# Sample attention with the four column groups of TensorE issued in turn

## The diff under test

The page buffers become four, so that four batches stand in SBUF at once. A step g of the keys now is one head of four batches: 16 transposes into four PSUM banks, two of which ScalarE copies and two VectorE, then four score products in the four column groups, then four for the new keys. The values loop over heads, pages and, innermost, the four batches; the new tokens' product has 128 rows instead of 32, and GpSimd zeroes the rows beyond 32 once. Output products, routers and norms are put between these stages in a new order.

```diff
-        page = raw[:, 0:3, :].rearrange("p s (a n) -> p (s a) n", a=4)
-        kt_s, q_blk = raw[:, 3, 0:1024]..., raw[:, 3, 1024:2048]...
+        page = raw[:, 0:4, :].rearrange("p s (a n) -> p (s a) n", a=4)
+        kt_s = [A(A_P, 4, 512), A(A_QT, 4, 512)]
+        q_blk = [k_t[:, t, 0:512].rearrange("p (a n) -> p a n", a=16) for t in range(2)]
...
+        B_NEW, B_SS, B_SV, B_OT = 4, 5, 6, 7
...
 # SyncE, load_pages
-                if s >= 3:
-                    sp.wait_ge(s_kp, H * (s - 2))
+                if s == 3:
+                    sp.wait_ge(s_ust, 32)
+                if s in (4, 8):
+                    sp.wait_ge(s_kp, s)
+                if s == 12:
+                    sp.wait_ge(s_vd, 1)
...
 # SyncE, first expert's weights
-                    sp.wait_ge(s_kp, 2 * NB * H)
+                    sp.wait_ge(s_vd, 2)
...
 # ScalarE (VectorE the same for banks 2 and 3, with s_kd)
-            for m in range(NB * H):
-                act_e.wait_ge(s_kp, m + 1)
-                if m >= 2:
-                    act_e.wait_ge(s_sss, m - 1)
-                act_e.activation(kt_s[:, m % 2, :], ps[:, m % 3, :], ACT.Copy).then_inc(s_kc, 1)
+            def page_t(g):
+                act_e.wait_ge(s_kp, g + 1)
...
+                if g >= 2:
+                    act_e.wait_ge(s_sss, g - 1)
+                for b in range(2):
+                    act_e.activation(kt_s[g % 2][:, b, :], ps[:, b, :], ACT.Copy).then_inc(s_kc, 1)
...
 # VectorE, the order of the work
             sample_softmax(0)
+            o_lo(3)
+            residual(0)
+            for g in range(4, 8):
+                page_t(g)
             sample_softmax(1)
+            residual(1)
             sample_weights(0)
...
+            v.wait_ge(s_vd, 1)
+            o_squares(4)
+            residual(2)
+            o_norm(4)
+            sample_weights(1)
+            v.wait_ge(s_vd, 2)
+            o_squares(5)
...
 # TensorE
-            def page_transposes(m):
+            def page_transposes(g):
+
+                t, h = g // H, g % H
+                if g == 0:
+                    pe.wait_ge(s_sb, 16)
+                for b in range(4):
+                    if h == 0:
+                        pe.wait_ge(s_pg[b], 64 * (t + 1))
+                    if g >= 1:
+                        pe.wait_ge(s_kc if b < 2 else s_kd, 2 * g - 1 + b % 2)
+                    if g == 4 and b == 2:
+                        pe.wait_ge(s_he, 4)
+                    for k in range(PAGES):
+                        last = pe.transpose(ps[:, b, P * k:P * k + P], page[:, PAGES * b + k, P * h:P * h + P], ident)
                 last.then_inc(s_kp, 1)
...
+            def sample_scores(g):
+
+                t, h = g // H, g % H
...
+                pe.wait_ge(s_kc, 2 * g + 2)
+                pe.wait_ge(s_kd, 2 * g + 2)
+                for b in range(4):
+                    pe.matmul(ps[32 * b:32 * b + 32, B_SS + t, :], q_blk[t][:, H * b + h, :], kt_s[g % 2][:, b, :], start=h == 0, stop=h == H - 1,
+                              tile_position=(0, 32 * b))
+                for b in range(4):
+                    last = pe.matmul(ps[32 * b:32 * b + 32, B_NEW, 32 * t:32 * t + 32], q_blk[t][:, H * b + h, :], k_t[:, h, 512:544],
+                                     start=h == 0, stop=h == H - 1, tile_position=(0, 32 * b))
+                last.then_inc(s_sss, 1)
+
+            def sample_group(t):
+                page_transposes(4 * t)
+                for h in range(H):
+                    if h + 1 < H:
+                        page_transposes(4 * t + h + 1)
+                    sample_scores(4 * t + h)
...
+            def sample_values(t):
+
+                pe.wait_ge(s_pe, t + 1)
...
+                for b in range(4):
+                    pe.wait_ge(s_pg[b], 64 * (3 + t))
                 for h in range(H):
...
+                    for k in range(PAGES + 1):
+                        for b in range(4):
+                            x = P_STEP * t + NS * (H * b + h) + 64 * k
+                            v_rows = page[:, PAGES * b + k, P * h:P * h + P] if k < PAGES else v_nat[:, 4, P * h:P * h + P]
+                            last = pe.matmul(ps[32 * b:32 * b + 32, B_SV, P * h:P * h + P], p_cols[:, x:x + 32], v_rows,
+                                             start=k == 0, stop=k == PAGES, tile_position=(0, 32 * b))
+                last.then_inc(s_vd, 1)
...
-            for t in range(2):
-                sample_transposes(t)
-                out_product(t, (0, 1))
-                sample_values(4 * t)
-                out_product(t, (2, 3))
-                for b in range(4 * t + 1, 4 * t + 4):
-                    sample_values(b)
-            o_transposes(4, P)
-            out_product(2)
+            sample_group(0)
+            o_transposes(3, P)
+            out_product(0)
+            sample_group(1)
+            out_product(1)
+            pe.wait_ge(s_ol, 4)
+            sample_transposes(0)
+            sample_values(0)
+            out_product(2)
+            sample_transposes(1)
+            sample_values(1)
+            o_transposes(4, P)
             pe.wait_ge(s_late2, 64)
+            out_product(3, (0,))
             h2_transposes(0)
...
```

More of the change, by code:

```diff
@@ L44 @@
 BUF = 15
+P_STEP = 5 * 64 + 32
 NE = 32
@@ L213, in build @@
         d_t = [raw[:, 1, 1024:1568], raw[:, 2, 0:544]]
-        page = raw[:, 0:3, :].rearrange("p s (a n) -> p (s a) n", a=4)
-        kt_s, q_blk = raw[:, 3, 0:1024].rearrange("p (a n) -> p a n", a=2), raw[:, 3, 1024:2048].rearrange("p (a n) -> p a n", a=32)
+        page = raw[:, 0:4, :].rearrange("p s (a n) -> p (s a) n", a=4)
+        kt_s = [A(A_P, 4, 512), A(A_QT, 4, 512)]
+        q_blk = [k_t[:, t, 0:512].rearrange("p (a n) -> p a n", a=16) for t in range(2)]
         pr = A(A_P, 4, 512)
@@ L218, in build @@
         o_nat, o_sq = A(A_ON, 512), A(A_SQ, 512)
-        s_smp, p_t = A(A_S, 2, 544), A(A_PT, 2, 5, 64)
-        p_cols = A(A_PT, 2 * 5 * 64 + 32)
+        s_smp, p_cols = A(A_S, 2, 544), A(A_PT, 2 * P_STEP)
+        p_t = [p_cols[:, P_STEP * t:P_STEP * t + 5 * 64].rearrange("p (k n) -> p k n", k=5) for t in range(2)]
         h_res, xg = A(A_H, NT, D), A(A_XG, D)
@@ L271, in build @@
         s_os, s_or, s_on, s_ot, s_oh_, s_ol = (sem(n) for n in ("o_squares", "o_root", "o_normed", "o_transposed", "o_hi", "o_lo"))
-        s_pg = [sem(f"pages_loaded{i}") for i in range(3)]
-        s_qb, s_kp, s_kc, s_sss = sem("q_blocks"), sem("pages_used"), sem("page_t_out"), sem("sample_scores")
+        s_pg = [sem(f"pages_loaded{i}") for i in range(4)]
+        s_qb, s_kp, s_sss = sem("q_blocks"), sem("page_groups_transposed"), sem("sample_score_groups")
+        s_kc, s_kd, s_vd = sem("page_t_out_on_scalar"), sem("page_t_out_on_vector"), sem("sample_values_done")
         s_smx, s_se, s_sa, s_ptr, s_pe = (sem(n) for n in ("sample_max", "sample_exp", "sample_weights", "sample_wt", "sample_wt_out"))
@@ L278, in build @@
         s_cum = sem("selections_summed")
-        s_pcz = sem("p_columns_zeroed")
+        s_pcz, s_vz = sem("p_columns_zeroed"), sem("sample_values_zeroed")
         s_late2 = sem("router_inputs_loaded")
@@ L412, in load_pages @@
                     sp.wait_ge(s_po, 4)
-                if s >= 3:
-                    sp.wait_ge(s_kp, H * (s - 2))
+                if s == 3:
[4 more added lines that the diff above has]
+                    sp.wait_ge(s_vd, 1)
                 for n in range(PAGES):
-                    sp.dma_start(page[:, PAGES * (s % 3) + n, :],
-                                 a[cache][0][bass.ds(number[b * PAGES + n], 1)].rearrange("a t h d -> (a t) (h d)")).then_inc(s_pg[s % 3], 16)
+                    sp.dma_start(page[:, PAGES * (s % 4) + n, :],
+                                 a[cache][0][bass.ds(number[b * PAGES + n], 1)].rearrange("a t h d -> (a t) (h d)")).then_inc(s_pg[s % 4], 16)
             for b in range(NB):
@@ L511, in _ @@
             pool.tensor_scalar(lin_bias, lin_bias, 1.0, None, ALU.add).then_inc(s_b1, 1)
+            pool.wait_ge(s_bh, 2)
+            pool.memset(v_nat[:, 4, :], 0.0).then_inc(s_vz, 1)
             pool.wait_ge(s_ze, LAST_UNIT[1])
@@ L526, in _ @@
             store(v_nat, "new_v_prompt", "new_v_sample")
-            pool.wait_ge(s_ust, 32)
-            pool.wait_ge(s_po, 4)
-            pool.memset(q_blk, 0.0).then_inc(s_qb, 1)
+            pool.wait_ge(s_sc, 16)
+            pool.memset(q_blk[0], 0.0)
+            pool.memset(q_blk[1], 0.0).then_inc(s_qb, 1)
             pool.wait_ge(s_a, 16)
@@ L544, in _ @@
             pool.wait_ge(s_qb, 2)
-            pool.wait_ge(s_sss, NB * H)
+            pool.wait_ge(s_sss, 2 * H)
             reload_x(2, s_xr[1])
@@ L551, in _ @@
             pool.dma_start(rw, a["router_w"][0].rearrange("(k p) e -> p k e", p=P)).then_inc(s_late2, 16)
-            pool.wait_ge(s_kp, 2 * NB * H)
+            pool.wait_ge(s_vd, 2)
             reload_x(4, s_xr[2])
@@ L713, in _ @@
```

(170 more changed lines are left out.)

2 lines of the change are left out of this document (removed).

## What the kernel has to compute

```python
k_past = cache_k[l][page_table].reshape(dec_batch, past_len, N_HEADS, QK_HEAD)   # 8, 512, 4, 128
v_past = cache_v[l][page_table].reshape(dec_batch, past_len, N_HEADS, VAL_DIM)
...
def _diff_attn_block(q, qpos, k, v, kpos, slopes, lam):
    s = jnp.einsum('bqhcd,bkhcd->bhcqk', q, k, preferred_element_type=jnp.float32) * (HEAD_DIM ** -0.5)
    dist = (qpos[:, None] - kpos[None, :]).astype(jnp.float32)
    s = s - slopes[None, :, None, None, None] * dist
    s = jnp.where(dist >= 0.0, s, NEG_INF)
    p = jax.nn.softmax(s, axis=-1)
    a = p[:, :, 0] - lam * p[:, :, 1]
    return jnp.einsum('bhqk,bkhe->bqhe', a.astype(v.dtype), v, preferred_element_type=jnp.float32)
...
o = (_rmsnorm(o, subln_g) * (1.0 - lambda_init)).astype(x.dtype).reshape(B, T, N_HEADS * VAL_DIM)
mix = jnp.concatenate([pool_out, o], axis=-1) @ w_out
h = x + mix
ff = _moe(_rmsnorm(h, norm2_g).reshape(B * T, D), router_w, router_b, w1, b1, w2, b2)
```

## Where the time went without the edit

| what | before |
| --- | --- |
| time, median of 3 (lowest to highest) | 1661.49 us (1659.58 to 1664.23) |
| time of the profiled execution | 1662.83 us |
| span of the profiled execution | 1660.5 us |
| PE (TensorE matmul) busy | 1535.7 us, 92% |
| PEld (weight load) busy | 1269.6 us, 76% |
| DVE (VectorE) busy | 1222.4 us, 74% |
| ACT (ScalarE) busy | 1004.4 us, 60% |
| POOL (GpSimd) busy | 430.9 us, 26% |
| HBM traffic over the span | 297 GB/s |
| chain that ended last | PE 88%, DVE 8%, DMA 2%, ACT 2%, issue 1% |

### Its profile

One profiled execution on the slowest core, in us unless ns is written; L12 is line 12 of the kernel. 1 busy time (PEld: TensorE's weight loads), 2 busy tenths in 40 slices (PEclk: granted clock), 3 DMA queues, 4 the chain that ended last, 5 costly groups with the idle time before them and its releaser, 6 DMA issues.

```text
span 1660.5 us, 23481 instructions
## 1 busy us (share of the span) xinstructions
PE 1535.7 (92%) x7948; PEld 1269.6 (76%) x7949; DVE 1222.4 (74%) x1036; ACT 1004.4 (60%) x894; POOL 430.9 (26%) x398
## 2 busy tenths in 40 slices
PE   6998679996799999999999999999999999999970
PEld 6997445886588888888888888888888888888850
DVE  4323941126688888888888888888888888888858
ACT  4333543014467777777677767776777777677732
POOL 1000000001333223322332333234323322332321
PEclk9998689997899999999999999999999999999995
DMA  8333025322789999999999999999999999999936
GB/s 249 110 104 128 1 77 195 127 108 80 290 316 358 342 359 360 362 361 359 353 365 347 359 359 364 364 354 358 352 352 367 357 363 360 361 362 342 353 129 259
DMA packets 93471, 475.97 MB, mean 287 GB/s; under 512 B 14410, under 2 KB 27354, under 8 KB 43665
## 3 DMA queue, kind: packets, MB, share of 16 engines
q1 hardware_dynamic: 81689, 449.85, 72.3%
q0 software_dynamic: 11744, 25.61, 4.1%
HBM read 468.62 MB, written 23.74 MB: 297 GB/s over the span
## 4 chain that ended last, share of the span: by engine, by line
PE 88%; DVE 8%; DMA 2%; ACT 2%; issue 1%; SPq 0%; POOLq 0%; DVEq 0%; ACTq 0%
PE ps L1632 63%; PE ps L1370 10%; PE ps L1611 3%; PE ps L1637 3%; PE ps L1531 2%; DVE arena L1334 2%; PE ps L1507 2%; DVE lo L957 1%; PE ps L1492 1%; PE ps L1605 1%; DVE arena L1056 1%; DVE stats L1060 1%; PE ps L1533 1%; ACT hi L655 1%; DVE arena L1072 0%
## 5 line engine op out<-in xcount | busy, mean ns | idle before, releaser
L957 DVE TENSOR_TENSOR lo<-raw,hi 128x2048 fp32r<-128x2048 f32 x268 | 605.4, 2289 | 135.6 <-ACT hi L655 135.3
L655 ACT ACTIVATE hi<-raw 128x2048 fp32r<-128x2048 f32 x268 | 498.9, 1910 | 68.0 <-PE ps L1632 61.1
L1632 PE MATMUL ps<-hi,t_hi 128*128 128x512 f32 x1536 | 446.5, 399 | 11.5 <-DVE t_lo L1236 5.2
L1632 PE MATMUL ps<-lo,t_hi 128*128 128x512 f32 x1536 | 434.0, 391 | 0.0
L1632 PE MATMUL ps<-hi,t_lo 128*128 128x512 f32 x1536 | 432.9, 390 | 0.0
L1632 PEld LDWEIGHTS ps<-hi,t_hi 128*128 128x128 f32 x1536 | 279.6, 189 | 75.2 <-DVE lo L957 11.4
L1632 PEld LDWEIGHTS ps<-lo,t_hi 128*128 128x128 f32 x1536 | 289.2, 188 | 62.5
L1632 PEld LDWEIGHTS ps<-hi,t_lo 128*128 128x128 f32 x1536 | 289.0, 188 | 61.0
L957 DVE TENSOR_TENSOR lo<-arena,hi 128x2048 fp32r<-128x2048 f32 x128 | 290.2, 2287 | 20.3 <-ACT hi L655 19.3
L655 ACT ACTIVATE hi<-arena 128x2048 fp32r<-128x2048 f32 x128 | 245.5, 1918 | 45.0 <-PE ps L1632 44.1
L592 POOL COPY idx_g<-idx 128x1 uint32 x30 | 68.9, 2298 | 320.6 <-PE ps L1611 320.6
(11 more groups left out here) (225 smaller groups left out, 1370.8 us busy)
## 6 DMA issues: line engine op xcount, KB each, us to landing
raw<-w SPq DMA_DIRECT2D x256, 1024.0 KB, 5.4
arena<-w SPq DMA_DIRECT2D x128, 1024.0 KB, 7.5
raw<-w_in SPq DMA_DIRECT2D x8, 1024.0 KB, 9.1
raw<-cache_k SPq DMA_DIRECT2D x32, 256.0 KB, 3.6
raw<-cache_v SPq DMA_DIRECT2D x32, 256.0 KB, 3.1
raw<-w_out SPq DMA_DIRECT2D x4, 1024.0 KB, 5.0
arena<-expert_rows SPq DMA_DIRECT2D x2, 2048.0 KB, 13.3
hi<-expert_rows SPq DMA_DIRECT2D x2, 2048.0 KB, 22.1
```

The source lines that it names most:

```text
L655: act_e.activation(hi[:, slot, :], raw_at(slot_raw), ACT.Copy).then_inc(s_hi, 1)
L957: v.tensor_tensor(lo[:, slot, :], raw_at(slot_raw), hi[:, slot, :].bitcast(F32), ALU.subtract).then_inc(s_lo, 1)
L1632: last = pe.matmul(ps[:, base_bank + b, :], lhs[l][:, row, :], r[:, ck.slot(j), at:at + 512], start=first_k and kk == 0 and q == 0, stop=F ...
```

## Timing with the edit

The kernel now needs 2.8% less time.

The changed kernel took 1615.33 us (median of 4, 1611.88 to 1617.3) where the kernel before took 1661.24 us beside it (median of 4): a ratio of 0.9719, 95% interval 0.9695 to 0.9744, 2.8% faster. Of 1661.24 us that is 46.7 us (42.5 to 50.7).

A forecast was written before the change was run, and what follows sets the result against it. TensorE was taken as the bound of the rewritten stretch; about 48 us freed, less new waits (6 us page loads, 3 us before each value stage, 3 us copy pipeline), net about 33 us: 1629 us, 8 in 10 between 1615 and 1658.

The forecast's parts named there:

- TensorE bounds the stretch, and what is saved there reaches the end: Sample scores and values: TensorE busy 51.51 of 52 us and all 67 us; net 33 us starts the expert stage earlier.
- The column groups run side by side: Sample scores and values: consecutive products in four column groups overlap, freeing about 48 us with the values and scores.
- The values fall from 42 us to about 16, since each short product has its own weight load: Sample values: 32 heads of 1.32 us fall to about 16 us, not the ideal 10.5, for weight loads.
- The scores fall from 33 us towards 11: Sample scores: products of pages and new keys, 1.04 us per page and head, fall from 33 us towards 11.
- The transposes stay: Sample scores: four transposes per page and head, 0.58 us, remain; no saving was forecast.
- Three sets of page loads expose 2 us each, 6 in all: Page loads: a 4.2 MB set takes 13 us behind an 11.5 us output product; three sets expose 6 us.
- 3 us before each value stage for the rearranged weights, 3 us for the copy pipeline: TensorE waits 3 us before both value stages for VectorE's rearranging; filling the longer copy pipeline costs 3 us more.

## Looking back

### Why the prediction was right in its mechanism and too small in its size

The main cause of the measured 46.7 us is that products in four column groups of TensorE run side by side. With the values alone put back to one column group at a time the kernel lost 26 us of the gain, and with each score product made to end before the next as well it took 1.0006 (0.9996 to 1.0016) times the time before: the gain was gone. That last kernel pays some 3.6 us for waits of its own, so all else in the change is worth about 3 us net there.

- *TensorE bounds the stretch, and what is saved there reaches the end.* Right. The expert stage begins as soon as the stages ahead of it end: its first row transposes start at 364.2 us instead of 417.7, 53.5 us earlier, and the span is 50.5 us shorter.
- *The column groups run side by side.* Right. Four score products of 512 columns take 0.88 us together, as one did before. At the full clock ten records of values in one column group take 1.09 us, and forty records in turn through four groups take 1.09 us as well: a factor of 4.0. The Trainium skill, "TensorEngine Tiling (Array Packing)", section "Key Properties", says that different tiles can execute weight loads and matmuls in parallel. The trace agrees.
- *The values fall from 42 us to about 16, since each short product has its own weight load.* This is the step that failed: the term was mis-sized. They fell to 10.7 us (6.13 and 4.57), and it was as much as that only because the first stage ran its first two heads at a lower clock. There was no cost of the weight loads to see: a record came every 29 ns (4.57 us / 160), although a weight load's own record lasts 110 ns, so the loads overlap as the products do. The term was also short of a second saving that the reasoning on column groups left out: the new tokens' product had 32 rows and now has 128, 96 of them zeros. With 32 rows a head took 1.32 us and with 128 rows 1.09 us, both in one column group at a time; 0.23 us in each of 32 heads make 7.4 of the 42.3 us before. The Trainium skill, "TensorEngine Tiling (Array Packing)", section "Key Properties", says that changing the tiling mode drains TensorE. The 0.23 us for two changes a head agree with it.
- *The scores fall from 33 us towards 11.* Nearly right, also a little small: eight steps of 1.06 us are 8.5 us. Together the two stages gave 31.6 + 24.8 = 56.4 us, where 48 us had been forecast.
- *The transposes stay.* Their number did, but not their cost: sixteen at a stretch instead of four saved 3.4 us (8 x 1.89 against 32 x 0.58), a term that the forecast put at nothing.
- *Three sets of page loads expose 2 us each, 6 in all.* The sum was right and its parts were not. The second set of keys and the second set of values were hidden; the first set of values cost 5.5 us alone. A set (the pages of four batches, 4.2 MB) had been priced at 13 us, from DMA's 319 GB/s when full, but its last load landed 20 us after the first was issued. The price left out what else is loaded then: from 259 to 280 us DMA moved 6.06 MB, 1.85 MB of it inputs of the residual, the norm and the router, which GpSimd issues (262.4 to 266 us) as soon as the last scores are done, among the page loads. At 319 GB/s 6.06 MB would take 19 us, an estimate from those figures. SyncE's own issuing is slow too, 9.7 us for the 16 loads (259.2 to 268.9 us, 0.3 to 1.3 us each); which of the two the wait is owed to was not separated.
- *3 us before each value stage for the rearranged weights, 3 us for the copy pipeline.* Measured: 2.9 us once, the other lay under the wait for pages; 2.2 us for the pipeline. All new waits came to 10.6 us, where 15 us had been allowed, and they replace a wait of 2.2 us for the first copy in the kernel before.
- *Not foreseen.* TensorE's waits in the norm, the router and the choice of experts grew from 8.5 to 11.9 us. The eight copies that build the sample queries, 1.5 us on VectorE's chain of the prompt attention, go to a place where no wait for them shows. The expert stage is 3.0 us longer: it took 1244.0 to 1247.3 us in the six kernels made from the changed one, which keep its order, and 1242.8 us before; one trace of before doesn't settle whether that is the change or the run. The first page transpose comes 5.0 us earlier (228.2 to 223.2 us), but 2.1 us of that lie ahead of the prompt's scores; that point lies between 158.1 and 161.8 us in the changed kernel and those six, and at 160.7 us before, so these 2.1 us are within the spread. Of the other 2.9 us the copies explain 1.5; the rest is open.

So the forecast of 33 us, 1629 us in all, was short by the values, their overlap and the array's shape together (5.3 us too little, the largest single term), by the scores (2.5 us), by the transposes (3.4 us) and by waits priced 4 us too high.

### What to carry to other kernels

Products that are narrower than the array and stand in a row should be looked at for their column group: if consecutive ones go to different groups, four take the time of one, down to 29 ns a record here, and the order of the loops decides it, not the number of accumulators. Keep all of them in one shape of the array, even where that means multiplying rows of zeros: with one column group at a time it saved 0.23 us of 1.32 us a head (with the groups in turn it was not run). When TensorE gets four times faster in a stage, look at what feeds it, and at which other loads are issued at the same time: here the page loads and a short rearrangement on VectorE, harmless before, cost 8.4 us.

### What the runs showed that was not expected

- When each score product was cut into four quarters and a batch's quarters (8 records) followed each other in its column group, a step of 32 records took 2.29 us instead of the 3.6 us of 32 x 113 ns, and records that come later in the program started ahead of earlier ones of a busy group. With 40 records to a group the border is seen too. This is the timeline of PE with the values in one column group at a time and the heads innermost, where the last records of one batch (arena alone, new tokens) and the first of the next (raw, pages) alternate:

```profile
287.74 0.71 PE L1586 MATMUL ps<-arena 128*32 128x128 f32 x5
288.18 0.30 PE L1586 MATMUL ps<-raw,arena 128*32 128x128 f32 x1
288.28 0.27 PE L1586 MATMUL ps<-arena 128*32 128x128 f32 x1
288.31 0.27 PE L1586 MATMUL ps<-raw,arena 128*32 128x128 f32 x1
288.39 0.27 PE L1586 MATMUL ps<-arena 128*32 128x128 f32 x1
```

  The next batch's record starts 0.03 us behind one of the old batch, and a record of the old batch starts after it. So an order that means to keep groups apart still overlaps at its borders, and an experiment that is to take the overlap away has to wait for each product.
- After TensorE had waited 5.5 us for pages in the changed kernel, its granted clock was 0.50 from 279.5 to 281.6 us, the lower of its two levels (1.2 and 2.4 GHz), and 1.00 again from 283.3 us. The first two heads took 2.1 and 1.7 us (they start at 279.52 and 281.63 us, the third at 283.28 us) instead of 1.1 us: 1.6 us on top of the wait. Behind the shorter wait of 2.9 us before the second value stage it stayed at 1.00 (300 to 305.4 us). With the values in one column group at a time it fell there too, behind a wait of the same 2.9 us (0.70 from 314 to 318 us).
